# Three score steps to a group in six PSUM banks, expansions in the same banks, two output banks

## What was changed

- A group has three steps; their scores go to banks 0 to 5. There are still four buffers for the exponentials (a fifth is used for step 3 alone).
- The expansions and turns have no banks of their own: they go into score banks whose exponential has been taken, in the order 0, 2, 1, 3 behind the values of a group's first step and beginning with 4, 5 behind those of the second. None stand behind the third. The scores of a group wait until all units in their banks are copied out.
- The values of a step now come before its parts.
- Passes sum alternately into banks 6 and 7.
- From the latents to the heads: the last unit's transposes, rotary keys, packing of keys and the first expansions (now evicted by ScalarE, in banks 4, 7, 0, 6) come in another order; the first scores are issued before the last latent tile is turned. The parts of a head are put in another order, and one list of blocks too.

```diff
@@ HeadPlan @@
-             first(3), before(3, 0) + before(3, 1), own(3, range(1, 7)), before(3, 2)]
+             first(3), before(3, 0), own(3, range(1, 7)), before(3, 1) + before(3, 2)]
...
+    def scores(self, q):
+        banks = sorted({2 * (st["g"] % 3) + i for st in self.groups[q] for i in range(2)})
+        self.order.append(("qk", q, [self.in_bank[b] for b in banks if self.in_bank[b] is not None]))
+        for st in self.groups[q]:
+            for b in (2 * (st["g"] % 3), 2 * (st["g"] % 3) + 1):
+                self.in_bank[b], self.exp_of[b] = None, st["g"] + 1
...
-            return min(len(parts), int((x + 117) * 72 / 260))
+            return min(len(parts), int((x + 122) * 72 / 260))
...
-        for q in range(n_groups):
-            pr = (self.steps[2 * q], self.steps[2 * q + 1])
-            if q + 1 < n_groups:
-                self.order.append(("qk", q + 1))
+        for q, pr in enumerate(self.groups):
+            if q + 1 < len(self.groups):
+                self.scores(q + 1)
+            self.spots = [0, 1]
...
-                while done < due(g):
-                    self.put(parts[done])
-                    done += 1
+                self.order.append(("pv", st, cut if early else 0, n_es))
+                if ends and not early:
+                    self.order.append(("fin", st["es"][-1], True))
+                    turns.append(st["es"][-1]["P"])
+                if n == 0:
+                    self.spots = [0, 2, 1, 3]
+                elif n == 1:
+                    self.spots = [4, 5] + self.spots
+                if n < 2:
+                    goal = due(g + 1)
+                    while done < goal or n == 1 and done % 2:
+                        self.put(parts[done])
+                        done += 1
...
-                self.order.append(("pv", st, cut if early else 0, n_es))
@@ build @@
-    pT = [v3(kb, 2, 512) for kb in (161, 163, 74, 76)]
+    pT = [v3(kb, 2, 512) for kb in (161, 163, 74, 76, 165)]
+    pT_of = lambda g: pT[4 if g == 3 else g % 4]
@@ pe: bank_of_unit @@
             if u["before"] is not None:
                 out_of_unit(u["before"])
+            elif u["exp"]:
+                h.wait_ge(s["exp"], u["exp"])
@@ pe: dest, scores @@
-            return ps[:, 2 * (st["g"] % 2) + u["o"] // 4, u["o"] % 4 * 128:(u["o"] % 4 + u["n"]) * 128]
+            return ps[:, 2 * (st["g"] % 3) + u["o"] // 4, u["o"] % 4 * 128:(u["o"] % 4 + u["n"]) * 128]
...
-            h.wait_ge(s["exp"], 2 * q)
...
+                h.wait_ge(s["exp"], GROUP * q)
+                h.wait_ge(s["kp"], NT)
+            for u in held:
+                out_of_unit(u)
@@ pe: values @@
+                bank = 6 + u["P"] % 2
                 if u["begins"]:
-                    if u["P"]:
-                        h.wait_ge(s["on"], u["P"])
+                    if u["P"] >= 2:
+                        h.wait_ge(s["on"], u["P"] - 1)
@@ act: exps @@
-            for st in (HP.steps[2 * q], HP.steps[2 * q + 1]):
-                g, sb_ = st["g"], 2 * (st["g"] % 2)
+            for st in HP.groups[q]:
+                g, sb_ = st["g"], 2 * (st["g"] % 3)
                 h.wait_ge(s["qk"], g + 1)
                 if g >= 4:
                     h.wait_ge(s["pv"], g - 3)
...
-                e.activation(out=pT[g % 4], in_=ps[:, sb_:sb_ + 2, :], func=AF.Exp).then_inc(s["exp"], 1)
+                e.activation(out=pT_of(g), in_=ps[:, sb_:sb_ + 2, :], func=AF.Exp).then_inc(s["exp"], 1)
```

More of the change, by code:

```diff
@@ L143 @@
 NEARLY = 7
+GROUP = 3
+N_FIRST = 15
+FIRST_BANKS = (4, 7, 0, 6)
 SEL_WHY = "sel is laid out in prep_inputs from the core's number alone"
@@ L233, in __init__ @@
             b["begins"] = a["P"] != b["P"]
-        self.unit, self.units, self.order, self.in_bank = {}, [], [], {4: None, 5: None, 7: None}
-        self.spin = self.act_n = self.dve_n = 0
+        self.groups = [self.steps[i:i + GROUP] for i in range(0, len(self.steps), GROUP)]
+        self.unit, self.units, self.order = {}, [], []
+        self.in_bank = {b: None for b in range(8)}
+        self.exp_of = {}
+        self.act_n = self.dve_n = 0
         self.mask_no, self.qk_last, self.pv_last, self.q_last, self.row_end = {}, {}, {}, {}, {}
@@ L252, in new_unit @@
         by = "dve"
-        if key[0] in ("qn", "qr") or key[0] == "k" and key[2] < 6:
+        if key[0] in ("qn", "qr") or key[0] == "k" and key[2] < 6 or len(self.units) < N_FIRST:
             by = "act"
[L255 to L258, removed]
+        if self.spots is None:
+            bank = FIRST_BANKS[len(self.units) % len(FIRST_BANKS)]
+        else:
+            bank = self.spots.pop(0)
+            self.spots.append(bank)
+        u = dict(id=key, by=by, no=len(self.units) + 1, bank=bank, before=self.in_bank[bank], exp=self.exp_of.get(bank, 0))
+        self.in_bank[bank] = u
         if by == "act":
@@ L279, in parts @@
             two = lambda *key: [(key, 0), (key, 1)]
[L280 to L286, removed]
+            out += two("qn", hd, 0) + two("qr", hd, 0) + two("k", hd, 0)
+            for t in range(1, 16):
+                out += two("k", hd, t)
+                if t == 7:
+                    out += two("qn", hd, 1) + two("qr", hd, 1)
+                out += two("v", hd, t - 1)
+            out += two("v", hd, 15)
         return out
@@ L296, in due @@
                 x = base + (x - base) * 1.3
-            return min(len(parts), int((x + 117) * 72 / 260))
-        while done < due(-1):
+            return min(len(parts), int((x + 122) * 72 / 260))
+        self.spots = None
+        while done < 2 * N_FIRST:
             self.put(parts[done])
             done += 1
-            if done == 12:
-                self.order.append(("tail15",))
-        turns = []
-        self.order.append(("qk", 0))
-        n_groups = len(self.steps) // 2
-        for q in range(n_groups):
-            pr = (self.steps[2 * q], self.steps[2 * q + 1])
-            if q + 1 < n_groups:
-                self.order.append(("qk", q + 1))
+        self.scores(0)
+        self.order.append(("tail15",))
+        self.tail_after = [self.in_bank[6], self.in_bank[7]]
+        self.first_out = {0: self.in_bank[6], 1: self.in_bank[7]}
+        self.spots = [1, 2, 3]
+        while done < 2 * N_FIRST + 6:
+            self.put(parts[done])
+            done += 1
+        turns = []
+        for q, pr in enumerate(self.groups):
+            if q + 1 < len(self.groups):
+                self.scores(q + 1)
+                ahead = len(self.groups[q + 1])
+            self.spots = [0, 1]
             for st in pr:
@@ L323, in walk @@
                     self.order.append(("min", st))
-            for st in pr:
+            for n, st in enumerate(pr):
                 g = st["g"]
@@ L337, in walk @@
                     turns.append(st["es"][cut - 1]["P"])
-                while done < due(g):
-                    self.put(parts[done])
-                    done += 1
+                if g == len(self.steps) - 1:
+                    self.zb_after = [self.in_bank[4], self.in_bank[5]]
+                    self.order.append(("zb", range(8)))
+                self.order.append(("pv", st, cut if early else 0, n_es))
[9 more added lines that the diff above has]
+                    while done < goal or n == 1 and done % 2:
+                        self.put(parts[done])
+                        done += 1
                 if done == len(parts) and not self.last_exp:
                     self.last_exp = len(self.units)
-                if ready and done % 2:
+                if ready and n < 2 and done % 2:
                     self.put(parts[done])
@@ L346, in walk @@
                 for P_ in ready:
-                    self.order.append(("turn", self.new_unit("turn", P_)))
+                    if n < 2:
+                        self.order.append(("turn", self.new_unit("turn", P_)))
+                    else:
+                        turns.append(P_)
                 if hd == 0 and 4 <= i < 12:
@@ L354, in walk @@
                         self.order.append(("own", k))
-                if g == len(self.steps) - 1:
-                    self.zb_after = [self.in_bank[4], self.in_bank[5]]
-                    self.order.append(("zb", range(8)))
-                self.order.append(("pv", st, cut if early else 0, n_es))
-                if ends and not early:
-                    self.order.append(("fin", st["es"][-1], True))
-                    turns.append(st["es"][-1]["P"])
         self.order += [("zb", range(8, 12)), ("zb", range(12, 16))]
-        while self.spin % 3 != 2:
-            self.spin += 1
+        self.spots = [7]
         for P_ in turns:
@@ L377, in __init__ @@
         self.held = {b: ("exp", len(HP.steps)) for b in range(4)}
-        self.held.update({6: ("on", 4 * NHEAD), 7: ("dve_out", HP.dve_n)})
+        for b in range(4):
+            if HP.in_bank[b] is not None:
+                self.held[b] = (HP.in_bank[b]["by"] + "_out", HP.in_bank[b]["out"])
```

(133 more changed lines are left out.)

34 lines of the change are left out of this document (21 added, 13 removed).

## What the kernel has to compute

```python
def latent_attention(c_q, c_kv, k_rope, cos, sin, q_norm_g, w_uq, kv_norm_g, w_ukv):
    q = (rmsnorm(c_q, q_norm_g) @ w_uq).reshape(B, S, MLA_HEADS, QK_DIM)      # 16 heads, 128 + 64
    q_nope, q_pe = jnp.split(q, [QK_NOPE], axis=-1)
    q = jnp.concatenate([q_nope, apply_rope(q_pe, cos, sin)], axis=-1)
    kv = (rmsnorm(c_kv, kv_norm_g) @ w_ukv).reshape(B, S, MLA_HEADS, QK_NOPE + V_DIM)
    k_nope, v = jnp.split(kv, [QK_NOPE], axis=-1)
    k = jnp.concatenate([k_nope, broadcast(apply_rope(k_rope, cos, sin))], axis=-1)
    # per block of 128 queries and head
    s = jnp.einsum('bhqd,bhkd->bhqk', qi, kh) * QK_DIM ** -0.5
    p = jax.nn.softmax(jnp.where(mask, s, -1e30), axis=-1)
    return jnp.einsum('bhqk,bhkd->bhqd', p, vh)
```

## Baseline

| | |
|---|---|
| time, median of 3 | 3159.55 us (3158.23 to 3397.72) |
| the profiled execution's own time | 3178.12 us |
| its span on the slowest core (4) | 3176.6 us |
| spans of the eight cores | 3127.6 to 3176.6 us |
| TensorE busy | 3069.5 us (97%) |
| VectorE, ScalarE, GpSimd busy | 1037.1, 1032.7, 526.3 us |
| TensorE busy from 1000 to 1500 us | 482.33 of 500 us, granted clock 1.00 |
| TensorE busy from 350 to 420 us | 59.19 of 70 us, granted clock 0.91 |

### Profiler output for the unedited kernel

How to read it: one execution, slowest core, us unless ns; L and a number is a source line. 1 busy time by engine, 2 the same in 40 slices (tenths; PEclk the granted TensorE clock), 3 DMA queues, 4 the chain that set the end, 5 groups by cost and what they waited for, 6 DMA issues and landing times.

```text
span 3176.6 us, 62651 instructions; the slowest of 8 cores (3127.6 to 3176.6 us)
## 1 busy us (share of the span) xinstructions
PE 3069.5 (97%) x25760; PEld 1829.1 (58%) x25760; DVE 1037.1 (33%) x1866; ACT 1032.7 (33%) x1265; POOL 526.3 (17%) x689
## 2 busy tenths in 40 slices
PE   7999999999999999999989999999999999999999
PEld 4555567777777777777755545444444444444444
DVE  5443353434434434433340004226042111111114
ACT  5655544445444454444431112112110000000012
POOL 1000032333322332232211110000000000000010
PEclk9988999999999999999978999999999999999999
DMA  8875400000100000000076785355444444444485
GB/s 145 133 119 93 77 4 8 22 9 22 22 15 9 8 9 8 8 9 9 2 146 113 128 145 80 54 86 93 79 77 69 75 79 75 77 76 78 75 166 172
DMA packets 50537, 212.20 MB, mean 67 GB/s; under 512 B 5970, under 2 KB 6226, under 8 KB 46930
## 3 DMA queue, kind: packets, MB, share of 16 engines
q0 software_dynamic: 42192, 178.21, 33.8%
q1 hardware_dynamic: 8066, 29.99, 3.3%
HBM read 377.98 MB, written 8.39 MB: 122 GB/s over the span
## 4 chain that ended last, share of the span: by engine, by line
PE 92%; DVE 3%; issue 2%; ACT 1%; DMA 1%; DVEq 0%; POOL 0%; ACTq 0%; POOLq 0%
PE ps L910 35%; PE ps L817 8%; PE ps L767 8%; PE ps L850 7%; PE ps L673 7%; PE ps L761 6%; PE ps L811 5%; PE ps L1024 3%; PE ps L1081 3%; PE ps L976 2%; PE ps L936 1%; PE ps L964 1%; DMA AR<-xaT 1%; PE ps L674 1%; PE ps L727 1%
## 5 line engine op out<-in xcount | busy, mean ns | idle before, releaser
L910 PE MATMUL ps<-AR 128*128 128x512 bf16 x5088 | 1119.5, 383 | 0.0
L910 PEld LDWEIGHTS ps<-AR 128*128 128x128 bf16 x5088 | 501.0, 99 | 607.4 <-issue 46.1
L1188 ACT ACTIVATE AR<-ps 128x1024 bf16<-128x1024 f32 x520 | 504.0, 1021 | 591.3 <-PE ps L817 591.3
L767 PE MATMUL ps<-AR 128*128 128x512 bf16 x1280 | 347.1, 384 | 17.1 <-DVE AR L1414 4.5
L850 PE MATMUL ps<-AR 128*128 128x129 bf16 x4160 | 329.7, 221 | 17.6 <-DVE AR L1500 17.3
L850 PEld LDWEIGHTS ps<-AR 128*128 128x128 bf16 x4160 | 270.4, 98 | 85.5 <-issue 40.3
L1474 DVE CAST AR<-ps 128x512 bf16<-128x512 f32 x256 | 177.1, 692 | 401.7 <-PE ps L761 399.9
L673 PE MATMUL ps<-AR 128*128 128x512 bf16 x1024 | 285.3, 409 | 20.4 <-DMA AR<-xaT 20.2
L761 PE MATMUL ps<-AR 128*128 128x128 bf16 x4096 | 290.4, 221 | 2.1 <-ACT AR L1177 2.1
L817 PE MATMUL ps<-AR 128*128 128x256 bf16 (+1 forms) x2560 | 280.1, 258 | 0.0
L761 PEld LDWEIGHTS ps<-AR 128*128 128x128 bf16 x4096 | 255.4, 99 | 33.2 <-issue 4.2
(11 more groups left out here) (166 smaller groups left out, 2540.7 us busy)
## 6 DMA issues: line engine op xcount, KB each, us to landing
AR<-wts POOLq DMA_DIRECT2D x256, 512.0 KB, 6.2
AR<-xaT POOLq DMA_DIRECT2D x14, 2048.0 KB, 15.2
AR<-xoT SPq DMA_DIRECT2D x16, 512.0 KB, 5.7
AR<-xo SPq DMA_DIRECT2D x8, 1024.0 KB, 11.3
y<-AR SPq DMA_DIRECT2D x16, 512.0 KB, 5.7
AR<-xaT POOLq DMA_DIRECT2D x8, 512.0 KB, 30.2
AR<-xqT POOLq DMA_DIRECT2D x2, 2048.0 KB, 15.2
AR<-rows SPq DMA_DIRECT2D x12, 256.0 KB, 8.3
```

Source lines behind the costliest of these rows:

```text
L767: ins = e.matmul(ps[:, bank, :], w[:, k, c0:c0 + 128], mv, start=(k == 0), stop=(k == 3))
L910: ins = e.matmul(ps[:, b + half, :], w3[:, k, :], act(k)[:, half * 512:(half + 1) * 512], start=(k == 0), stop=(k == 15))
L1188: e.activation(out=pT[g % 4], in_=ps[:, sb_:sb_ + 2, :], func=AF.Exp).then_inc(s["exp"], 1)
```

## Timing with the edit

The edit cost 12.2% of the run time.

| | before | after |
|---|---|---|
| time, us | 3158.89 (3156.92 to 3397.72, 4 runs) | 3546.68 (3545.93 to 3593.44, 4 runs) |
| cores' spans in the profiled execution, us | 3127.6 to 3176.6 | 3540.2 to 3544.4 |
| granted clock of those cores | 0.971 to 0.990 | 0.983 to 0.985 |
| TensorE busy, slowest core | 3069.5 us (97%) | 3094.8 us (87%) |

The ratio is 1.122, 95% interval 1.118 to 1.126: slower by 12%. In some executions two or more cores have a stretch at a granted clock between its two levels and take longer, whatever the kernel.

What follows compares the result with a forecast made beforehand. TensorE, almost always at work from about 420 to 1,700 us, sets the end by its order of issue. 3159.6 us plus 363 (2.1 us a group, times 173) minus 60 gives 3463, stated as 3460 us, range 3350 to 3540.

Steps and rivals of the forecast that it cites:

- The exponentials wait for the values: Expansions sharing banks with late exponentials idle TensorE 0.45 us at bank 2 and about 1.15 us at bank 4 a group.
- The drain ahead of the scores: Before a group's next scores, the last expansion must be drained from its bank: 0.5 us of TensorE idle a group.
- The savings: Output-bank drain wait 17.3 us, row-shape switches 17 us, other short waits and passage from the latents some 25: about 60 us removed.
- The base: Time of the kernel before, to which the predicted costs and savings were added: 3159.6 us.
- The other side: The three bank waits are hidden because ScalarE's results come early; only savings remain, about 3,100 us; chance of faster 0.14.

## Afterwards

### Why the direction was right and the range too low

The kernel became slower by 12%, 3158.9 to 3546.7 us. The main cause is that three steps are scored ahead while there are still four buffers for exponentials, and that the expansions take their banks from those very exponentials. With six buffers and nothing else changed in the order (three of the 16 tiles of a core's own tokens share one place to make room, with the same work), the time fell from 3546.7 to 3255.9 us, and the expansions' waits for the exponential from 226.6 us to about 1 us. The forecast was slower, 3460 us in a range of 3350 to 3540. The time fell 7 us outside it.

In what follows a *tail* is the modelled end of the last matmul before a wait, which the profile books as busy: a wait costs its idle time and this tail. Undisturbed cores are those whose granted clock stayed on its two levels: they took 3128 us before and 3542 us after. A group is three steps, and there are 174.

**The exponentials wait for the values: right, in mechanism and size.** The prediction put 0.45 us a group on the second expansion, which needs bank 2, and 1.15 us on the one that opens the second slot in bank 4: 277 us for 173 groups. The profile shows 226.6 us of idle time in 322 waits; with the 0.15 to 0.17 us of tail that each costs besides, about 280 us. The waits are of these two kinds: 155 of about 0.26 us and 167 of 0.8 to 1.5 us, so with the tail some 0.43 and 1.28 us each. Giving the opener another bank, with four buffers kept, took 185 of the 226.6 us away and brought the kernel to 3376 us on undisturbed cores, against 3542 us. So the buffers make the exponentials late, and bank 4 first is what makes most of that lateness visible.

Sharing a bank makes this wait necessary: the expansion writes where the exponential reads. "PSUM — Partial Sum Buffer" of the Trainium skill, section "PSUM bank collisions raise a hardware error", says to guard PSUM with semaphores by bank and quadrant of 32 partitions, or more simply by bank. No run here left that wait out; the experiments moved the exponential or the bank instead.

**The drain ahead of the scores: right mechanism, mis-sized. This is the step that failed.** The scores of a group wait until the last expansion before them is copied out of PSUM. That was put at 0.5 us a group, 87 us. It measured 169 us of idle time in 174 waits and, with some 0.07 us of tail each, about 181 us. The short ones (153 waits up to 1.5 us, 94 us) are what had been foreseen; setting two steps' values instead of one's between the last expansion and the scores took 60 us off a kernel with six buffers. What was not foreseen are 21 waits of 1.8 to 5.4 us, together 75 us. VectorE works through its list in order. When a rotary query comes up, it stands until ScalarE has copied that query out, and ScalarE does so only behind the third exponential. Then come four operations of the rotation, and the casts for which the scores wait stand behind all of it. This stretch of the changed kernel shows it (L1251 is the exponential, L1235 ScalarE's copy of a rotary query, L1458 the first operation of the rotation, L1546 a cast of values, L860 and L866 the scores):

```profile
1123.25 1.02 ACT L1251 ACTIVATE AR<-ps 128x1024 bf16<-128x1024 f32 x1 [2.73 <-PE ps L899]
1124.17 0.59 ACT L1235 ACTIVATE AR<-ps 128x512 f32<-128x512 f32 x1
...
1124.86 0.69 DVE L1458 TENSOR_TENSOR AR<-AR 64x512 f32<-64x512 f32 x1 [7.45 <-ACT AR L1235]
...
1127.92 0.69 DVE L1546 CAST AR<-ps 128x512 bf16<-128x512 f32 x1
...
1131.30 1.46 PE L860 MATMUL ps<-AR 64*128 64x128 bf16 x19 [5.37 <-DVE AR L1546]
...
1132.69 2.34 PE L866 MATMUL ps<-AR 128*128 128x128 bf16 x19
```

The rotary query's copy starts at 1124.17 us, the rotation at 1124.86, and the first cast behind it only at 1127.92; the scores start at 1131.30 us after 5.37 us of idle time. With VectorE making that copy itself, 12 such waits with 30 us were left and the kernel was about 60 us faster on undisturbed cores; with the rotation put behind the casts the kernel took 3494.3 us, about 53 us less, and the long waits for casts were gone, though seven of about 4.3 us for the rotation itself came in. "PSUM — Partial Sum Buffer" of the Trainium skill, section "Engine vs sequencer instructions", says the queues of ScalarE and VectorE are strictly first in, first out; this trace agrees.

**The clock behind the long waits: a term put at nothing.** The long waits cost more than their idle time, because TensorE then ran at the lower of its two clock levels (1.2 in place of 2.4 GHz) for a while. The prediction had no term for it. Above, the 38 score matmuls of a group took 3.73 us from 1131.30 us on, behind a wait of 5.37 us. Those of another group, behind a wait of 0.77 us, took 2.27 us:

```profile
1108.09 0.84 PE L860 MATMUL ps<-AR 64*128 64x128 bf16 x19 [0.77 <-DVE AR L1541]
...
1108.86 1.50 PE L866 MATMUL ps<-AR 128*128 128x128 bf16 x19
```

And the busy time and matmuls of TensorE, its granted clock, and the DMA share and rate in two windows of 3 us:

```profile
1108.00:1111.00 3.00, 2.91 (x50) 1.00 0.00 0
1131.30:1134.30 3.00, 3.00 (x34) 0.50 0.02 5
```

In the heads of the changed kernel (core 7) the trace has 21 stretches with a granted clock of 0.50, together 89 us; before (core 1) it has 5, together 17 us. Each of the 21 begins within 1.5 us of the end of a wait of more than 2 us, 20 of them at one of the 21 long waits for the scores; none stands at a short wait. Matmuls of 129 columns started 108 ns apart in these stretches and 57 ns apart outside. At half the clock the stretches cost half their length, so the change lost an estimated 35 us more than the kernel before. The two kernels with fewer long waits bear this out: 31 us of such stretches with the copy on VectorE (an estimated 29 us of work won, beside 39 us less waiting ahead of the scores), 44 us with the rotation behind the casts (22 us, beside 35). No run changed the clock alone.

**The savings: somewhat larger than said.** The prediction took 60 us off: the wait for the only output bank, the switches of row shape, short waits and the passage from the latents. The first is shown, since its row of 17.3 us is gone; the passage gave 9.5 us. On undisturbed cores the kernel went from 3128 to 3542 us, 414 us more, while the two kinds of waits cost 280 + 181 = 461 us and the clock some 35 us. So some 80 us net were saved, as a remainder. How much of that the row switches gave was not measured by itself.

**The base.** The prediction added its sum to 3159.6 us. In the profiled execution of the kernel before, six of the eight cores had a stretch at a granted clock of 0.81 and took 3153 to 3177 us; the two without one took 3128 us, and in the changed kernel no core had one. So the base was about 27 us too high for this comparison. In all: 3463 + 3 (exponentials) + 94 (drain) + 35 (clock) - 22 (savings) - 27 (base) gives 3546 us; the savings are what closes this sum, so that it closes proves nothing.

**The other side** was that ScalarE's results come before the banks are needed and only savings remain, at 3,100 us. With six buffers just that happened to the exponentials, and the kernel still took 3255.9 us: 155 us of waits ahead of the scores stayed, and 65 us at the lower clock in the heads. With the short ones of these waits cut from 93 to 29 us too it took 3195.5 us. So in this order of work the gains did not outweigh the costs in any kernel that was run.

### What to carry to other kernels

When work is issued further ahead, count every buffer along its path, not only the PSUM banks: a group of three with four result buffers ties the producer to the consumer of the step just done, and whoever borrows the producer's banks waits with it. When a wait on all of an engine's drains stands ahead of a block, read that engine's whole list up to the last drain, with the rare long items (here a rotation of 2.8 us behind another engine's copy) and not only the common one. Look at the granted clock behind each rare long wait, since it can add to the idle time: here 21 long waits with 75 us of idle time came with an estimated 35 us lost to the lower clock. And take the base of a sum from cores without a disturbed stretch.

### What was not expected of the hardware

Waits behind expansions and values cost TensorE 0.15 to 0.17 us more than the idle time in their row: 1.43 us from start to start in place of 1.26. Over the 322 waits for an exponential that is some 50 us which the profile books as busy matmul time. TensorE's busy time rose from 3016.1 us (core 1 before, undisturbed) to 3094.8 us with the same 25,760 matmuls; these tails and the slower matmuls at the lower clock are both in it.

A mean granted clock of 0.97 to 0.98 through the heads looks like a small, even loss. It is 21 short stretches at 0.50 (89 us on core 7), and each begins where a wait of 2.4 to 5.4 us ends. TensorE was 76% busy over the heads, and the 0.2 to 1.5 us waits, far more frequent, had no such stretch behind them.
